# Squares of the input, spread of the rotary key and decay product of the keys moved off GpSimd, in a two-block float32 kernel

## The edit

GpSimd's loop over the input's squares goes: ScalarE squares the eight tiles of the input, and VectorE adds them up between its two rounds of angles. The third split of a slab on ScalarE and VectorE (`in0_v`) is called elsewhere in the list. The rotary key is copied to the eight heads by eight transfers on SyncE's queue, ahead of the load of the slab `out{l}_0`. The decay product of the keys is done by VectorE, right after line 2362; the chunk ends (line 2370) follow it, and the decay product of the queries (line 2363) moves behind the first products of level 0, ahead of `retention_output(0)`.

```diff
+        INPUT_SQUARES = 3
+        def spread_slot(l):
+            return f"out{l}_0"
 # TensorE and ScalarE
-                pe.wait_ge(krope_spread, cnt.next(krope_spread))
+                pe.wait_ge(krope_spread, 16 * MLA_H * (l + 1))
-                act.wait_ge(krope_spread, cnt.next(krope_spread))
+                act.wait_ge(krope_spread, 16 * MLA_H * (l + 1))
 # ScalarE, start of layer 0
                 if l == 0:
+                    for m in range(DT):
+                        f(A(INPUT_SQUARES + m)[:, 0, :], h[:, m, :], ACT.Square).then_inc(cnt.up(input_square_ready), 1)
                     prepare(f"in{l}_k")
                     for n in range(2):
+                        if n:
+                            prepare(f"in{l}_v")
                         act.wait_ge(angle_ready, cnt.next(angle_ready))
...
-                    prepare(f"in{l}_v")
 # VectorE
+            def sum_input_squares():
+                total = A(51)[:, 0, :]
+                for m in range(1, DT):
+                    dve.wait_ge(input_square_ready, m + 1)
+                    if m > 1:
+                        dve.wait_ge(cnt.sem, cnt.value)
+                    tt(total, total if m > 1 else A(INPUT_SQUARES)[:, 0, :], A(INPUT_SQUARES + m)[:, 0, :],
+                       ADD).then_inc(cnt.up(squares_summed if m == DT - 1 else dve_done), 1)
...
                         ts(ang, ang, 3.1415925, -3.1415925, MIN, MAX).then_inc(cnt.up(angle_ready), 1)
+                        if n == 0:
+                            sum_input_squares()
+                    prepare(f"in{l}_v")
                     for n in range(2):
                         dve.wait_ge(sine_ready, cnt.next(sine_ready))
...
-                    prepare(f"in{l}_v")
...
                     tt(A(29, 2), A(29, 2), A(35, 2), MUL).then_inc(cnt.up(gram_inputs_ready), 1)
-                    tt(A(10, 2), A(10, 2), A(27, 2), MUL).then_inc(cnt.up(r_decayed), 1)
-                    dve.wait_ge(k_decayed, cnt.next(k_decayed))
-                    dve.wait_ge(cnt.sem, cnt.value)
+                    tt(A(12, 2), A(12, 2), A(35, 2), MUL).then_inc(cnt.up(k_decayed), 1)
+                    dve.wait_ge(k_decayed, l + 1)
+                    dve.wait_ge(gram_inputs_ready, l + 1)
...
+                def queries_decayed():
+                    tt(A(10, 2), A(10, 2), A(27, 2), MUL).then_inc(cnt.up(r_decayed), 1)
+                    retention_output(0)
-                spread_beside = {0: lambda: retention_output(0), 1: lambda: retention_output(1), 3: mixed_lows}
+                spread_beside = {0: queries_decayed, 1: lambda: retention_output(1), 3: mixed_lows}
 # GpSimd
-            for m in range(DT):
-                pool.wait_ge(x_loaded[m // 2], 16)
...
-                    pool.tensor_tensor(sq, h[:, m, :], h[:, m, :], ALU.mult).then_inc(cnt.up(pool_done), 1)
...
-                pool.wait_ge(slab_split, split_index[f"kv_up{l}"] + 1)
-                src = A(30)[64:96]
-                pool.tensor_copy(A(31, 8)[64:96], src.broadcast_to((32, 8, T))).then_inc(cnt.up(krope_spread), 1)
...
-                pool.tensor_tensor(A(12, 2), A(12, 2), A(35, 2), ALU.mult).then_inc(cnt.up(k_decayed), 1)
 # SyncE
+                if where is spread_slot:
+                    sp.wait_ge(psum_ready, finished(("rg", l, 1)))
+                    sp.wait_ge(krope_ready, l + 1)
+                    for hd in range(MLA_H):
+                        sp.dma_start(A(31 + hd)[64:96], A(30)[64:96]).then_inc(krope_spread, 16)
```

More of the change, by code:

```diff
@@ L431, in two_blocks @@
         squares_summed = sem("squares_summed")
+        input_square_ready = sem("input_square_ready")
         epsilon_ready = sem("epsilon_ready")
@@ L2851, in _ @@
             cnt = Count()
-            total, sq = A(51)[:, 0, :], A(50)[:, 0, :]
-            pool.wait_ge(slab_split, 1)
-            for m in range(DT):
-                pool.wait_ge(x_loaded[m // 2], 16)
-                if m:
-                    pool.wait_ge(cnt.sem, cnt.value)
-                    pool.tensor_tensor(sq, h[:, m, :], h[:, m, :], ALU.mult).then_inc(cnt.up(pool_done), 1)
[L2859 to L2863, removed]
             pool.wait_ge(con_loaded, 16)
@@ L2872, in _ @@
                         cnt.up(latents_summed if to else pool_done), 1)
-                pool.wait_ge(krope_ready, cnt.next(krope_ready))
-                pool.wait_ge(psum_ready, finished(("rg", l, 1)))
-                pool.wait_ge(slab_split, split_index[f"kv_up{l}"] + 1)
-                src = A(30)[64:96]
-                pool.tensor_copy(A(31, 8)[64:96], src.broadcast_to((32, 8, T))).then_inc(cnt.up(krope_spread), 1)
-                pool.wait_ge(cnt.sem, cnt.value)
                 v, first, gate = A(14, 2), A(8, 2), A(0, 2)
@@ L2891, in _ @@
                     pool.tensor_copy(first, v).then_inc(cnt.up(values_ready), 1)
-                pool.wait_ge(cnt.sem, cnt.value)
-                pool.wait_ge(decays_ready, cnt.next(decays_ready, 4))
-                pool.wait_ge(bonus_product_ready, cnt.next(bonus_product_ready))
-                pool.tensor_tensor(A(12, 2), A(12, 2), A(35, 2), ALU.mult).then_inc(cnt.up(k_decayed), 1)
                 chunked = lambda t: A(t, 2).rearrange("p a (c t) -> p (a c) t", t=RW_CHUNK)
@@ L2937, in turn @@
                                  A(source, tiles)[base + o * size:base + (o + 1) * size]).then_inc(signal, 16)
-            layer_of = {f(l): (f, l) for l in range(DEPTH) for f in (krope_slot, ret_slot, qrope_slot)}
+            layer_of = {f(l): (f, l) for l in range(DEPTH) for f in (krope_slot, ret_slot, qrope_slot, spread_slot)}
             for n, (name, cols) in enumerate(plan):
```

## The computation

```python
def rms_norm(x, g):
    y = x * lax.rsqrt(jnp.mean(x * x, axis=-1, keepdims=True) + NORM_EPS)
    return y * g

# each of two layers
p = rms_norm(h, attn_norm[l]) @ w_in[l]          # split into p_a, p_b, p_c
y_a = rwkv7_mixer(p_a, ...)      # state <- state*w + sa (kk*a) + v k;  y = state r
y_b = retention_mixer(p_b, positions)            # rotary, decay mask, chunks
y_c = mla_mixer(p_c, positions, ...)             # 8 heads; one rotary key for all heads
h = h + concat([y_a, y_b, y_c]) @ w_out[l]
h = h + (silu(gate) * up) @ w_down[l]
```

## Baseline

| what | before |
|---|---|
| median of three runs | 2005.17 us (2004.16 to 2005.29) |
| profiled execution, its own time | 2005.63 us |
| its span in the profile | 2003.8 us |
| TensorE matmul busy | 1939.0 us (97%) |
| VectorE busy | 1112.7 us (56%) |
| ScalarE busy | 825.2 us (41%) |
| GpSimd busy | 72.3 us (4%), 47 instructions |
| chain that ended last: TensorE, VectorE, ScalarE | 87%, 9%, 2% |

### Its profile

How to read it: one execution, slowest core, us unless ns; L and a number is a source line. 1 busy time by engine, 2 the same in 40 slices (tenths; PEclk the granted TensorE clock), 3 DMA queues, 4 the chain that set the end, 5 groups by cost and what they waited for, 6 DMA issues and landing times.

```text
span 2003.8 us, 28013 instructions
## 1 busy us (share of the span) xinstructions
PE 1939.0 (97%) x11924; PEld 1558.9 (78%) x11924; DVE 1112.7 (56%) x1551; ACT 825.2 (41%) x1178; POOL 72.3 (4%) x47
## 2 busy tenths in 40 slices
PE   7998889999999999988999999999999999899998
PEld 6875678888888888647788888887788777689887
DVE  7568745543444544876544334447766674342474
ACT  4247524321222313774432222236554654335273
POOL 4010100000000000110000000000000000020000
PEclk9999999999999999999999999999999999999999
DMA  5340013223322323101122232233222222213102
GB/s 214 106 121 1 4 43 105 87 83 114 105 85 82 118 86 109 55 1 46 64 98 86 87 120 90 80 96 144 86 83 104 86 68 101 105 46 106 63 12 84
DMA packets 27500, 168.95 MB, mean 84 GB/s; under 512 B 3376, under 2 KB 3632, under 8 KB 12144
## 3 DMA queue, kind: packets, MB, share of 16 engines
q1 hardware_dynamic: 27376, 167.16, 24.2%
HBM read 161.77 MB, written 2.10 MB: 82 GB/s over the span
## 4 chain that ended last, share of the span: by engine, by line
PE 87%; DVE 9%; ACT 2%; issue 1%; DMA 1%; SPq 0%; POOL 0%; DVEq 0%; ACTq 0%; POOLq 0%
PE accumulators L698 25%; PE accumulators L700 25%; PE accumulators L699 25%; PE accumulators L724 4%; DVE ring_low L2072 1%; PE accumulators L838 1%; ACT ring_high L1514 1%; PE accumulators L980 1%; DVE accumulators L2318 1%; DVE arena L2331 1%; PE accumulators L946 1%; PE accumulators L929 1%; DVE arena L2382 1%; PE accumulators L1379 1%; DMA ring<-slabs_in 1%
## 5 line engine op out<-in xcount | busy, mean ns | idle before, releaser
L698 PE MATMUL accumulators<-arena_split,ring_high 128*128 128x512 f32 x2164 | 856.4, 396 | 22.1 <-DVE ring_low L2174 10.4
L699 PE MATMUL accumulators<-arena_split,ring_high 128*128 128x512 f32 x2164 | 845.0, 390 | 0.0
L700 PE MATMUL accumulators<-arena_split,ring_low 128*128 128x512 f32 x2164 | 844.9, 390 | 0.0
L698 PEld LDWEIGHTS accumulators<-arena_split,ring_high 128*128 128x128 f32 x2164 | 408.1, 189 | 117.4 <-issue 13.9
L699 PEld LDWEIGHTS accumulators<-arena_split,ring_high 128*128 128x128 f32 x2164 | 408.2, 189 | 87.8 <-issue 4.8
L700 PEld LDWEIGHTS accumulators<-arena_split,ring_low 128*128 128x128 f32 x2164 | 408.0, 189 | 85.5
L1514 ACT ACTIVATE ring_high<-ring 128x2048 fp32r<-128x2048 f32 (+3 forms) x161 | 281.3, 1748 | 414.1 <-PE accumulators L700 412.2
L2072 DVE TENSOR_TENSOR ring_low<-ring,ring_high 128x2048 fp32r<-128x2048 f32 (+3 forms) x161 | 338.5, 2103 | 186.0 <-ACT ring_high L1514 185.2
L1532 ACT ACTIVATE arena<-accumulators 128x512 f32<-128x512 f32 x72 | 43.1, 598 | 277.2 <-DVE accumulators L2053 277.2
L2053 DVE TENSOR_TENSOR accumulators<-accumulators,rstd 128x512 f32<-128x512 f32 x72 | 50.3, 698 | 119.2 <-PE accumulators L700 119.2
L2536 DVE TENSOR_TENSOR arena<-arena,accumulators 128x512 f32<-128x512 f32 x44 | 30.2, 687 | 119.7 <-PE accumulators L700 118.1
(11 more groups left out here) (357 smaller groups left out, 1764.7 us busy)
## 6 DMA issues: line engine op xcount, KB each, us to landing
ring<-slabs_in SPq DMA_DIRECT2D x115, 1024.0 KB, 4.8
ring<-slabs_in SPq DMA_DIRECT2D x38, 704.0 KB, 4.0
ring<-slabs_in SPq DMA_DIRECT2D x4, 576.0 KB, 3.7
h<-x_in SPq DMA_DIRECT2D x4, 512.0 KB, 7.5
con<-con_in SPq DMA_DIRECT2D x1, 2048.0 KB, 9.2
arena<-arena SPq DMA_DIRECT2D x8, 256.0 KB, 4.1
out<-arena SPq DMA_DIRECT2D x8, 256.0 KB, 2.0
ring<-slabs_in SPq DMA_DIRECT2D x2, 768.0 KB, 4.3
```

Source lines behind the costliest of these rows:

```text
L698: pe.matmul(out, weight[0], right[0], start=start, stop=False)
L699: pe.matmul(out, weight[0], right[1], start=False, stop=False)
L700: return pe.matmul(out, weight[1], right[0], start=False, stop=stop)
```

## On the chip

The kernel now needs 0.55% less time.

| what | before | after |
|---|---|---|
| median time | 2004.66 us (2003.7 to 2005.29, 4 runs) | 1994.73 us (1992.83 to 1997.88, 4 runs) |
| ratio after to before | | 0.9945, 95% interval 0.9928 to 0.9961 |
| profiled execution, own time and span | 2005.63 us, 2003.8 us | 1992.83 us, 1991.0 us |
| mean granted clock of that execution | 0.993 | 0.996 |

The kernel became 9.9 us faster by the medians (0.55%). The profiled executions lie 12.8 us apart: the one of after is the fastest of its four, and the one of before is slower than any of its four. So the places are read from these two traces, and the whole from the medians.

A forecast was written before the change was run, and what follows sets the result against it. TensorE, busy for 97% of the span, was taken as the bound, so gains come only from waits of it or its chain: 2.1 + 2.8 + 1.0 = 5.9 us, about 1999.3 us, likeliest between 1996.0 and 2003.5 us.

The forecast's parts named there:

- the three places: Where TensorE or the chain ahead of it waits: start 2.1 us, attention 2.8 us, recurrence 1.0 us.
- The start: Once, TensorE's wait for the fourth slab's low part would vanish, leaving no wait up to the attention: 2.1 us.
- I count the whole 2.1 us: At the start, TensorE's full wait for the low part of the fourth slab counted as gain: 2.1 us.
- moving the split of that slab ahead of the second sine: At the start, together with GpSimd's absence, would make the fourth slab ready in time; no separate size given.
- The attention: In each layer, ScalarE's 1.47 us wait for GpSimd's rotary key copy would shrink: 1.4 us per layer, 2.8 us in all.
- The recurrence: In each layer, faster removal-key products less a loss in level 0: 0.5 us net per layer, 1.0 us in all.
- The 2.04 us to be had ahead of the Gram products: In each layer, removal-key products would lose their stretch beside GpSimd's key product: 3.45 us against 1.41 us.
- about 1.5 us would be given back in level 0: In each layer, GpSimd's 1.91 us product, released by the queries' product, might block VectorE's retention output: about 1.5 us lost.

## Afterwards

### Why the prediction was wrong in size

The forecast was 1999.3 us, a gain of 5.9 us, with 1996.0 us as the lower bound; measured were 1994.73 us, a gain of 9.9 us. The direction and the three places were right. What failed is the size of the terms, which came out too small in all three places.

**Main cause of the outcome.** GpSimd's instructions had held up VectorE's operations with operands in SBUF, and TensorE and ScalarE had waited for VectorE. With them gone, the traces show 3.8 us gained at the start, 1.4 and 2.3 us ahead of the attention in the two layers, and 2.0 and 0.9 us around the Gram products (the first small products of the recurrence): 10.4 us, close to the 9.9 us of the medians. A part of that, 1.6 us at the start and 1.1 us around the first layer's Gram products, is not the waits themselves but TensorE's granted clock, which had fallen to 0.50 behind them.

**The start: forecast 2.1 us, found 3.8 us.** The step "I count the whole 2.1 us" took TensorE's wait for the fourth weight slab as the whole price. The wait was 2.06 us, and behind it eight passes started 0.43 us apart instead of 0.23 us. From the first pass on the fourth slab to the first on the fifth it took 12.7 us; where a wait of 1.52 us had no fall of the clock behind it, it took 11.1 us, and where the wait was filled with products that nothing reads, 11.0 us, with the clock at 1.00. So the forecast priced the wait without the fall, and the fall was another 1.6 us. The Trainium skill, "TensorE: Matmul & The Clock Gate", section "What's actually happening", says that the clock has two levels and that a monitor sets them by how busy the engine has been; the 0.50 and 1.00 of these windows agree. The forecast also gave a share to moving the split of that slab ahead of the second sine. With the split put back TensorE still ran on without a wait, and the kernel took 1995.65 us beside 2006.95 us of the kernel before on the same chip.

**The attention: forecast 1.4 us a layer, found 1.4 and 2.3 us.** The step took the wait of ScalarE for GpSimd's copy of the rotary key, 1.47 us, which is right for the first layer. It left out that GpSimd held VectorE there as well. In both layers one product of VectorE took 4.09 us instead of 0.69 us beside the copy. In the second layer GpSimd's next product, which followed the copy, stretched four more products of VectorE from 2.83 to 4.92 us, and ScalarE's first exponential waited 0.70 us for VectorE on top. With the copy alone replaced by the transfers the two layers gained 3.7 us together.

**The recurrence: forecast 0.5 us net a layer, found 2.0 and 0.9 us.** The 2.04 us to be had ahead of the Gram products came (2.2 us). The guess that about 1.5 us would be given back in level 0, the first step of the triangle's inverse, was right in its mechanism and slightly high: 1.2 to 1.3 us. GpSimd's next product, released by the queries' product, held the second retention product at 2.2 instead of 0.7 us. With the retention output ahead of the queries' product that loss was gone, and the kernel took 1992.36 us beside 2006.95 us of the kernel before. What was missing in the first layer is again the clock: the Gram products behind the old wait ran at 0.50 and took 4.58 instead of 3.03 us, and 1.1 us of this reached level 0. In the second layer of the same execution they kept their clock, so this gain comes in some executions only.

**The rule behind it.** Reading GpSimd's rows beside VectorE's gave the right pairs at the start and in the recurrence; the pair ahead of the attention was missed. The Trainium skill, "SBUF — State Buffer", section "Who interferes with whom", states that a VectorE instruction with two SBUF inputs and a GpSimd instruction that reads SBUF lock each other out for a whole instruction. The traces agree: 2.21 us for a product of 0.69 us that ended 0.5 us after GpSimd's, and 1.29 us as ever for two additions with an operand in PSUM.

Of the 12.8 us between the two profiled executions, 2.0 us lie behind the changed places, where no instruction was changed. Of these, 1.5 us lie where the clock fell at 940.7 us in the trace of the kernel before, a fall that none of the other seven traces has; where the other 0.5 us lie was not found.

### What to carry to other kernels

When GpSimd works beside a VectorE that others wait for, compare the durations of one shape with and without it; the excess, not GpSimd's own idle or busy share, is what moving it away can give. Price a wait of TensorE such as those here (2.06 to 2.63 us) with the clock that may fall behind it: look at the granted clock of the first microseconds after the wait, not only at the idle time, and at what of the stretch reaches the next engine. And when work is moved to free one engine, ask what its end now releases, and on whom that instruction falls: swapping two instructions was worth another 1.3 us a layer here.

### What the runs showed of the hardware

In the kernel before, the granted clock did not fall in the wait but about a microsecond after work had begun again: 0.96 to 0.99 for the first 0.9 to 1.2 us behind the waits of 2.06 and 2.64 us, then 0.50 for about 3 us. That is not always so. With the keys' product alone moved, TensorE waited 2.57 us at the start, until 48.59 us, and the clock fell within the wait, by the windows of that trace:

```profile
48.00:48.25 0.25, 0.00 (x0) 0.00 (x0) 0.25 (x1) 0.22 (x2) 0.00 (x0) 0.99 0.00 0
48.25:48.59 0.34, 0.00 (x0) 0.00 (x0) 0.29 (x1) 0.34 (x1) 0.00 (x0) 0.50 0.00 0
```

Nor does every wait bring a fall: behind 2.63 us the same 192 products took 3.03 us in one layer and 4.58 us in the other, in one execution. The changed kernel still has falls elsewhere, as at 248 to 251 us, so the clock is not settled by this change.

On the chips of the experiments the same kernel spread over 10 us (2002.3 to 2012.8 us), with the mean granted clock at 0.995 in the fastest run and 0.988 in the slowest; which stretches make that difference the traces at hand do not tell.
